# Gate products of a streaming encoder step as four 64 by 64 matmuls on quarters of the array, with a head-swapped copy for the second gate

### What does this kernel compute?

```python
def rg_lru(x, h0, pos0, w_a, b_a, w_i, b_i, lam):
    B, T, _ = x.shape
    xb = x.reshape(B, T, N_LRU_HEADS, LRU_BLOCK)        # 16 heads x 64
    r = sigmoid(einsum('bthi,hij->bthj', xb, w_a).reshape(B, T, D_LRU) + b_a)
    i = sigmoid(einsum('bthi,hij->bthj', xb, w_i).reshape(B, T, D_LRU) + b_i)
    log_a = -LRU_C * r * softplus(-lam)
    a = exp(log_a)
    mult = sqrt(-expm1(2.0 * log_a))
    bterm = mult * (i * x)
    # h[t] = a[t] * h[t-1] + bterm[t]
    ...

xl, gl, xp, gp, ml, mp = split(rmsnorm(x) @ w_in)
xc, new_conv = causal_conv(xl, conv_s, conv_w, conv_b)
h, new_lru = rg_lru(xc, lru_s, pos0, ...)
```

### What does the change do?

The weights of a gate are held as two 64 by 64 blocks stacked on the partitions, not as a block-diagonal 128 by 128. Each gate becomes two matmuls of contraction 64 and 64 output rows. The first gate reads each half of xcb and writes the same half of its bank. The second gate reads a copy of xcb with its halves exchanged (XSW), made by two transfers of 64 partitions each on the SyncE queue; so the four matmuls use four different pairs of input and output halves. A step "swap" stands in SyncE's order right behind xcb, and the gates wait for it.

```diff
-EVEN = dict(... asc=0.1043, a2=2.545, xcb=0.5282)
+EVEN = dict(... swap=0.5285, ... xcb=0.5282)
-ODD = dict(... xcb=0.5535)
+ODD = dict(... swap=0.5538, ... xcb=0.5535)
...
-           ("ml", "pe"), ("tgl", "act"), ("tml", "act"), ("sml", "dve"), ("xcb", "act"), ("gates", "pe"),
+           ("ml", "pe"), ("tgl", "act"), ("tml", "act"), ("sml", "dve"), ("xcb", "act"), ("swap", "sp"), ("gates", "pe"),
...
-    WA = sb("wa", [128, 8 * 128], BF16)
-    WI = sb("wi", [128, 8 * 128], BF16)
+    WA = sb("wa", [128, 8 * 64], BF16)
+    WI = sb("wi", [128, 8 * 64], BF16)
...
+    XSW = [sb("xsw%d" % i, [128, 512], BF16) for i in range(2)]
+    XSWS = [sb("xsws%d" % i, [128, 128], BF16) for i in range(2)]
...
+    def swaps(it):
+        return 32 * ((it[1] if it[0] == SAMPLE else l_list.index(it)) // 2 + 1)
...
                 pe.wait_ge(s["xcb"], R("xcb", S, c))
                 pe.wait_ge(s["wgld"], 32)
-                pe.matmul(take(step, it, 0)[:, 0:N], lhsT=wa_v[:, c, :], rhs=xcb_of(it), start=True,
+                pe.wait_ge(swapped(it), swaps(it))
+                ba, bi = take(step, it, 0), take(step, it, 1)
+                xcb, xsw = xcb_of(it), xsw_of(it)
+                pe.matmul(ba[0:64, 0:N], lhsT=wa_v[0:64, c, :], rhs=xcb[0:64], start=True, stop=True)
+                pe.matmul(bi[64:128, 0:N], lhsT=wi_v[0:64, c, :], rhs=xsw[0:64], start=True, stop=True)
+                pe.matmul(ba[64:128, 0:N], lhsT=wa_v[64:128, c, :], rhs=xcb[64:128], start=True,
                           stop=True).then_inc(s["gates"], 1)
-                pe.matmul(take(step, it, 1)[:, 0:N], lhsT=wi_v[:, c, :], rhs=xcb_of(it), start=True,
+                pe.matmul(bi[0:64, 0:N], lhsT=wi_v[64:128, c, :], rhs=xsw[64:128], start=True,
                           stop=True).then_inc(s["gates"], 1)
...
+            elif step == "swap":
+
+                sp.wait_ge(s["xcb"], R("xcb", *it))
+                if back(l_list, it, 2):
+                    sp.wait_ge(s["gates"], 2 * R("gates", *back(l_list, it, 2)))
+                sp.dma_start(out=xsw_of(it)[0:64], in_=xcb_of(it)[64:128]).then_inc(swapped(it), 16)
+                sp.dma_start(out=xsw_of(it)[64:128], in_=xcb_of(it)[0:64]).then_inc(swapped(it), 16)
```

More of the change, by code:

```diff
@@ L29 @@
             scan=2.7608, out=3.0058, xphalo=0.8224, xp=0.5849, xpcopy=0.9341, win=0.9716, pl=1.9214, gp=0.5339,
-            mp=0.7333, tgp=0.6991, pg=0.8302, tmp=0.7486, smp=0.8463, spg=1.0036, add=1.245, atr=0.2844,
+            mp=0.7333, tgp=0.6991, pg=0.8302, tmp=0.7486, smp=0.8463, spg=1.0036, add=1.245, atr=0.2844, swap=0.5285,
             asq=-3.6563, asc=0.1043, a2=2.545, xcb=0.5282)
@@ L34 @@
            scan=2.4459, out=2.9391, xphalo=0.4085, xp=0.8732, xpcopy=0.9192, win=1.2352, pl=1.443, gp=-0.1538,
-           mp=0.8184, tgp=0.6201, pg=1.0488, tmp=0.8496, smp=0.8552, spg=1.1, add=1.2175, atr=-0.0003,
+           mp=0.8184, tgp=0.6201, pg=1.0488, tmp=0.8496, smp=0.8552, spg=1.1, add=1.2175, atr=-0.0003, swap=0.5538,
            asq=-3.2442, asc=-0.8186, a2=1.605, xcb=0.5535)
@@ L284, in build_program @@
     d_cvec = din("cvec_in", [128, 96])
-    d_w_rg_a = din("w_rg_a", [128, 8 * 128])
-    d_w_rg_i = din("w_rg_i", [128, 8 * 128])
+    d_w_rg_a = din("w_rg_a", [128, 8 * 64])
+    d_w_rg_i = din("w_rg_i", [128, 8 * 64])
     d_w_pool = din("w_pool", [128, 4 * 256])
@@ L425, in build_program @@
     s_save = slots("w_saved", RING_N)
+    s_sw = slots("swapped", 2)
+    s_sws = slots("swapped_s", 2)
     s_c = slots("c_in", 6)
@@ L543, in xcb_of, with xsw_of, swapped @@
         return work(XCB, XCBS, l_list, it)
+    def xsw_of(it):
+        return work(XSW, XSWS, l_list, it)
+    def swapped(it):
+        return (s_sws if it[0] == SAMPLE else s_sw)[turn(l_list, it, 2)]
+    def swaps(it):
+        return 32 * ((it[1] if it[0] == SAMPLE else l_list.index(it)) // 2 + 1)
     def x_src(k):
@@ L1318, with heads @@
         rows[r0:r0 + v.shape[0]] = v
-    def blocks(w):
-        out = np.zeros((2, 64, 8, 2, 64), np.float32)
+    def heads(w, first):
         w = f(w)[0].reshape(8, 2, 64, 64)
-        for h in range(2):
-            out[h, :, :, h, :] = w[:, h].transpose(1, 0, 2)
-        return out.reshape(128, 1024)
+        return f(np.concatenate([w[:, first].transpose(1, 0, 2), w[:, 1 - first].transpose(1, 0, 2)])).reshape(128, 512)
     shared = {
@@ L1329 @@
         "w_in": f(f(w_in)[0].reshape(8, 128, NM, 128).transpose(2, 1, 0, 3).reshape(NM, 128, 1024)),
-        "cvec_in": f(rows.T), "w_rg_a": blocks(w_rg_a), "w_rg_i": blocks(w_rg_i),
+        "cvec_in": f(rows.T), "w_rg_a": heads(w_rg_a, 0), "w_rg_i": heads(w_rg_i, 1),
         "w_pool": f(f(w_pool)[0].transpose(1, 0, 2).reshape(128, 1024)), "pool_scale": f(pool_scale).reshape(1024),
```

### What does the profiler show before the change?

How to read it: one execution, slowest core, us unless ns; L and a number is a source line. 1 busy time by engine, 2 the same in 40 slices (tenths; PEclk the granted TensorE clock), 3 DMA queues, 4 the chain that set the end, 5 groups by cost and what they waited for, 6 DMA issues and landing times.

```text
span 1035.5 us, 20642 instructions; the slowest of 8 cores (1025.9 to 1035.5 us)
## 1 busy us (share of the span) xinstructions
PE 959.4 (93%) x4640; PEld 440.7 (43%) x4640; DVE 810.4 (78%) x1250; ACT 742.8 (72%) x1273; POOL 517.4 (50%) x773
## 2 busy tenths in 40 slices
PE   4899888848999989999999999999999999999995
PEld 2344333313444434444444444444444444444442
DVE  3577787764578978889797988889888888777866
ACT  4687767662588767878778777777877677777743
POOL 5255555443356645455454566545655464444552
PEclk9999999968999989999999999999999999999998
DMA  8997999557676875667567694657566554455453
GB/s 210 227 198 110 226 196 203 138 131 169 153 194 199 211 168 135 173 163 225 155 179 192 149 226 144 199 146 191 165 191 182 161 145 131 149 162 156 108 137 127
DMA packets 144744, 176.66 MB, mean 171 GB/s; under 512 B 79345, under 2 KB 83953, under 8 KB 144626
## 3 DMA queue, kind: packets, MB, share of 16 engines
q1 hardware_dynamic: 136562, 160.67, 56.6%
q0 software_dynamic: 8064, 14.68, 10.5%
HBM read 143.50 MB, written 29.12 MB: 167 GB/s over the span
## 4 chain that ended last, share of the span: by engine, by line
PE 68%; DVE 10%; issue 8%; ACT 7%; DMA 3%; POOL 2%; SPq 1%; DVEq 0%; ACTq 0%; POOLq 0%
PE psum L587 45%; PE psum L639 9%; PE psum L649 8%; DVE wk L880 3%; PE psum L659 2%; DVE ub L855 2%; DMA mg<-xp 1%; PE psum L621 1%; DVE wk L870 1%; PE psum L623 1%; PE psum L630 1%; DVE wk L962 1%; ACT L771 1%; ACT wk L747 1%; ACT junk L675 1%
## 5 line engine op out<-in xcount | busy, mean ns | idle before, releaser
L587 PE MATMUL psum<-ut,wr 128*128 128x512 bf16 x2816 | 648.8, 384 | 17.5 <-ACT wk L771 10.7
L587 PEld LDWEIGHTS psum<-ut,wr 128*128 128x128 bf16 x2816 | 276.0, 99 | 352.9 <-issue 39.7
L880 DVE SCALAR_TENSOR_TENSOR wk<-psum,cvec,wk 128x511 f32<-128x511 f32 (+2 forms) x192 | 143.7, 748 | 30.0 <-ACT convh L703 10.6
L639 PE MATMUL psum<-wout,mg 128*128 128x512 bf16 x512 | 118.3, 385 | 14.5 <-POOL mg L1142 14.5
L649 PE MATMUL psum<-wpg,u2t 128*128 128x512 bf16 x528 | 119.6, 379 | 6.1 <-DMA u2t<-u 3.2
L1158 POOL TENSOR_TENSOR xrt<-xrt 128x1024 f32<-128x1024 f32 x29 | 74.9, 2584 | 91.5 <-DVE xrt L994 90.2
L697 ACT ACTIVATE wk<-psum,cvec 128x512 f32<-128x512 f32 x64 | 50.0, 782 | 95.4 <-PE psum L587 85.5
L1039 POOL TENSOR_TENSOR stc<-stc,negh 128x1 f32<-128x1 f32 x66 | 62.3, 945 | 94.9 <-DVE stc L836 93.7
L1142 POOL TENSOR_TENSOR mg<-mg,wk 128x512 bf16<-128x512 bf16 x64 | 84.6, 1321 | 29.9 <-DVE wk L969 29.0
L1108 POOL TENSOR_TENSOR mg<-wk 128x512 bf16<-128x512 f32 x64 | 97.0, 1516 | 0.2 <-issue 0.2
L1039 POOL TENSOR_TENSOR sta<-sta,negh 128x1 f32<-128x1 f32 x33 | 28.8, 872 | 117.2 <-DVE sta L836 108.4
(11 more groups left out here) (151 smaller groups left out, 1504.6 us busy)
## 6 DMA issues: line engine op xcount, KB each, us to landing
wr<-win_bf SPq DMA_DIRECT2D x264, 256.0 KB, 3.5
xrt<-xp SPq DMA_DIRECT2D x32, 512.0 KB, 5.5
xs<-xp SPq DMA_DIRECT2D x30, 512.0 KB, 4.7
yp<-xrt SPq DMA_DIRECT2D x29, 512.0 KB, 4.4
wr<-w_in POOLq DMA_DIRECT2D x44, 256.0 KB, 9.1
win_bf<-wr SPq DMA_DIRECT2D x44, 256.0 KB, 10.7
xrt<-w_ple_gate SPq DMA_DIRECT2D x8, 512.0 KB, 9.7
p<-pp SPq DMA_DIRECT2D x32, 128.0 KB, 4.8
```

Source lines behind the costliest of these rows:

```text
L587: mm = pe.matmul(b[:, 0:N], lhsT=wv[:, kc, :], rhs=ut_v[:, kc, :], start=(kc == 0), stop=(kc == 7))
L639: mm = pe.matmul(b, lhsT=mg_of(S)[:, kc, j * 128:(j + 1) * 128], rhs=wout_v[:, kc, hf * 512:(hf + 1) * 512], start=(kc == 0), stop=(kc == 7))
L880: dve.scalar_tensor_tensor(out=acc[:, j:N], in0=bank("xl", it)[:, 0:N - j], scalar=w, in1=acc[:, j:N], op0=ALU.mult, op1=ALU.add).then_inc ...
```

### How fast was the old version?

| what | value |
|---|---|
| time, median of 3 runs | 1034.69 us (1033.83 to 1187.98) |
| the profiled execution: time, span of its slowest core | 1037.0 us, 1035.5 us |
| spans of the 8 cores | 1025.9 to 1035.5 us |
| granted TensorE clock of the 8 cores | 0.976 to 0.981 |
| busy share PE (matmul), PEld (weight load) | 93%, 43% |
| busy share DVE (VectorE), ACT (ScalarE), POOL (GpSimd) | 78%, 72%, 50% |
| PE busy in 100-300 us, 500-700 us, 700-900 us | 164.8, 199.0, 197.7 of 200 us |
| granted clock in the same stretches | 0.92, 1.00, 1.00 |
| DMA share in the same stretches | 0.79, 0.64, 0.57 |

### What did the forecast say?

TensorE was taken to bound the kernel from 500 to 965 us, but before 300 us the chain through the copy xcb to the gates. 1034.7 + 25 + 0, with a little for the clock, was given as about 1058 us, range 1030 to 1088.

### Faster or slower?

New time over old: 1.0278, so slower.

| | before | after |
|---|---|---|
| time, median | 1035.13 us (10 runs) | 1064.44 us (10 runs) |
| ratio, with its 95% interval | | 1.0278 [1.0263, 1.0293], slower |
| the profiled execution: time, span of its slowest core | 1037.0, 1035.5 us | 1062.89, 1061.3 us |
| mean granted TensorE clock of the cores | 0.976 to 0.981 | 0.972 to 0.976 |

A median counts all runs; a ratio, here and in the experiments, compares only runs in which no die ran at a lower clock than the other (9 of the 10 before, 8 of the 10 after).

The account below looks back on a forecast made before the run.

Parts of the forecast that it names:

- The quarter matmuls change nothing: At the gate matmuls: overlap saves at most 14 us, drains between shapes may cost it again; -10 to +17 us, middle 0.
- The wait in tiles 0 and 1: First 260 us: 4 to 6 us of new wait in 7 or 8 tight slots, a third absorbed, leaving about 25 us.
- The later tiles: Later stages: 4.1 us between copy end and gates, about what a small transfer needs, so the slack is there; 0 added.
- The clock: TensorE's waits in the first 260 us are followed by a lower granted clock; a little added, no separate size given.

### Why was the prediction right in its direction, and short by the later tiles?

The prediction was 1058 us with a range of 1030 to 1088; 1064.44 us was measured, against 1035.13 us before. The main cause of the loss is the wait of TensorE for the copy with the heads swapped, made by two small transfers between the bf16 copy of the convolution and the gate matmuls: TensorE waited 39.9 us for it in 17 slots. With the swap and its wait taken out and the quarter matmuls kept, the kernel took 1.0004 of the time before [0.999, 1.0018]; with the transfers kept and only the wait taken out, 1.001 [0.9998, 1.0021]; with the full matmuls of before and the wait put in, 1.0244 [1.0219, 1.027].

- **The quarter matmuls change nothing: right, and by the two opposed effects that it named.** The prediction put this term between -10 and +17 us with a middle of 0, because a full overlap would save one issue time and a drain at entry and exit, put at about 0.16 us each, would cost it again. In the trace the four quarters start within 0.01 us of each other, but stand 0.31 us behind the last full matmul and 0.35 us ahead of the next, where full matmuls follow each other at 0.215 us. From full matmul to full matmul that is 0.66 us, against 0.645 us for the pair: the two changes of shape cost (0.31 - 0.215) + (0.35 - 0.215) = 0.23 us, as much as the overlap saves. With two quarters at a time, and no swap, the group took 0.86 us and the kernel 1.0075 of the time before. The Trainium skill, "TensorEngine Tiling (Array Packing)", section "Key Properties", says that changing the tiling mode drains TensorE. The trace agrees that each change costs time, but does not show an empty engine: the quarters start at 655.76 us, before the modelled end of the last full matmul at 655.83 us. What it shows is that weight loads of 0.10 us, which before ran 0.22 us ahead of their matmul, start with the quarters and 0.01 us ahead of the next full matmul. Whether a drain or these loads set the 0.23 us, no run separates.
- **The wait in tiles 0 and 1: right in place, 7 us too much, and not by the queue that it named.** The prediction expected 4 to 6 us of new wait in 7 or 8 tight slots, a third of it absorbed, leaving 25 us. Measured were 27.9 us in 9 slots, 3.1 us each, and with the wait in these tiles alone the kernel took 1.0173 of the time before [1.0154, 1.0191], 18 us for 30.3 us of waits. The swap was to queue behind weight saves whose own landing took 10.8 us. It did not. SyncE issues in a fixed order and now stands waiting for the copy, so the saves come behind the swap: in all sixteen slots of these tiles the first transfer left 0.07 to 0.14 us after the copy. The wait was the landing itself; the transfer at 149.14 us, with no save ahead of it in its slot, took 4.96 us to land.
- **The later tiles: the step that failed.** The prediction saw 4.1 us between the end of the copy and the gates in one tight slot, took that as about what a small transfer needs, and put the later tiles at 0. They cost 14 us: with the wait from tile 2 on alone the kernel took 1.0132 of the time before [1.0112, 1.0151]. Two things were left out. The swap has to be issued first: in one such slot the copy ended at 629.51 us, SyncE was at two transposes (1.22 and 2.11 us of issue) and a weight load until shortly before 630.87 us, the second transfer left at 631.39 us and landed 3.51 us later, and the gates started at 635.25 us, 5.74 us after the copy. And the slot looked at was not the tightest: in two others the gates had followed the copy by 1.11 and 2.24 us before, and there TensorE waited 2.9 and 1.6 us. In all these are small waits, 0.9 to 2.9 us in 8 slots and 11.9 us together, but TensorE has hardly any idle time in that stage to absorb them (before, it was busy 685 of the 695 us from 270 to 965 us).
- **The sum, and luck.** The terms as written, 1034.7 + 25 + 0, give 1059.7 us, and a little more for the clock would be 1060 us or more; 1058 us is not their sum. The early term stood as 25 us and measured 18, the later one stood as 0 and measured 14. The two errors partly cancel, and that is luck: it is why 1058 us lay so near.
- **The clock: a small term, as said.** In the 0.65 us from the gates at 154.45 us on, behind a wait of 5.14 us, the granted clock was 0.50, the lower of the two levels of TensorE's clock (1.2 and 2.4 GHz), and the quarter matmuls lasted 0.60 to 0.63 us instead of 0.40 us. But in the kernel before the clock fell in the same stage too: over the same work, from 40 us to the first gates of tile 2, the mean granted clock was 0.93 before and 0.91 after, and TensorE was busy 198.4 and 201.6 us. At those gates the slowest core stood 14.2 us behind the kernel before; by these rows an estimated 3 us of that is the clock and the rest is waiting.

What stays open: between the full matmuls with the wait (1.0244) and the kernel after (1.0278) the intervals just meet; whether the quarters make the waits somewhat dearer was not settled. How the 14 us of the later tiles divide between late issue and too little slack is read from the trace alone; no run issued the swap earlier or from another queue.

### What carries over to other kernels?

Count a transfer between two steps from the end of the producer to the start of the consumer, with the issue of the queue's earlier entries and of every transfer that the consumer needs, not by its landing alone; then compare it with the shortest slack of each stage, not with the usual one. A wait in a stage where the bounding engine idles is partly absorbed (with the wait in tiles 0 and 1 alone, 30.3 us of waits cost 18 us), one in a stage where it is full comes through whole (with the wait from tile 2 on alone, 13.0 us of waits cost 14 us). And before matmuls are packed into parts of the array, price the two changes of shape: one group between full matmuls gained 0.215 us by its overlap and paid 0.23 us here. By these numbers packing would pay if more of it were done for each change; no run here tried that.

### What did the runs show of the hardware that was not expected?

- Four matmuls of 64 by 64 with 512 columns on the four quarters of the array run at the same time, their starts within 0.01 us, 0.40 us each, though two and two write different halves of the same PSUM bank. The Trainium skill, "TensorE: Matmul & The Clock Gate", "Part 3: Packing small matmuls — row/col tiling", says that small matmuls placed on different tiles of the array run concurrently; the trace agrees.
- A transfer of 64 KB from SBUF to SBUF took 2.9 us from issue to landing in the median of 128, and 1.9 to 9.1 us in all. The longest was issued at 104.92 us, in the stage from 40 to 165 us where the DMA engines were busy 0.91 of the time.
- A queue that stood still for 139 us in all, waiting ahead of 128 small transfers that nobody waited for, cost nothing measurable (1.001 of the time before [0.9998, 1.0021]): what stood behind it in the queue, weight loads among it, had that much slack here.
